# Column sums through TensorE with 128 moving columns, and constant products ahead of some of its waits

## The chip, the cores and the metric

The kernel runs on one core of a Trainium2 chip. The metric is the device time of one execution in microseconds (us). Before the change it is 2496.58 us, the median of three runs (2496.49 to 2502.85).

## What is computed

The reference is two residual networks one after the other, all in f32, on a sequence of 256 tokens and a context of 256, width 1024. The first has two layers. Each layer is three sublayers (a gated FFN, an attention, a gated FFN), and each sublayer normalises its input and its output:

```python
def _ffn_sublayer(h, mod, g_pre, g_post, w_in, w_out):
    shift, scale, gate = mod
    u = _modulate(_rmsnorm(h, g_pre), shift, scale)
    a, b = jnp.split(u @ w_in, 2, axis=-1)
    y = (jax.nn.silu(a) * b) @ w_out
    return h + MACARON_W * gate * _rmsnorm(y, g_post)
```

The attention of layer 0 is a differential one, that of layer 1 a neighbourhood one. The second network has two hybrid layers (latent attention, a gated delta rule, block attention side by side) behind one norm each, and a last norm.

## The kernel before, in words

Activations lie transposed: 128 of the 1024 features on the partitions, tokens along the free axis, in DC = 8 chunks. A weight product in f32 quality is three products of rounded halves (`product_step`, L914 to L916), with 128x128 weights and up to 512 moving columns. Weights come by DMA into a ring of two slots; ACT rounds them (L1601, `wh`), DVE makes the rest (L2095 or L2113, `wl`). Each engine has its own program, written out in order, and waits on counters; TensorE does nothing out of order over a wait.

The stages run in the order ffn00, da, ffn01, ffn10, na, ffn11, hy0, hy1. Between two stages lies what is called a seam here. Since features lie on partitions, a norm needs sums over partitions, and TensorE makes them: `stats` (L849) takes a 128x128 tile of squares as the stationary operand and one column of ones as the moving one (L855), so that column t of a PSUM bank holds the sums of 128 tokens. At a seam `postnorm` (L890) calls `stats` three times: for most of the sums, for the squares of the last chunk, and for two more sums of it. DVE reads them (L2158 and L2033 in `residual`, and L2172 on for the third), POOL takes the root (L1962), DVE rounds it into two parts (`two_parts`, L2029 and L2030) and signals `diag_ready`. Then `spread` (L859) multiplies the root's column, repeated along the free axis, with an identity (L865): it brings the root of each token to all partitions. There are two of these, one for the output's norm and one, after the second half of DVE's chain, for the next stage's input norm. DVE then scales the output and adds it to the residual (L2190, L2195), normalises chunk by chunk (L2071), ACT modulates and rounds (L1592, L1593), DVE makes the rest (L2080) and signals `u_ready`. TensorE takes the chunks as they come, in `together` (L926, three output banks, 9 matmuls per chunk) in the first network and in `pair` (L918, two banks, 6 matmuls per chunk) in the hybrids. The last layers (from na's output on) hold only 256 tokens, and their seams have half the tiles.

The same kind of sum stands in the heads of the differential attention (L1010) and in the hybrids (L1214, L1302, L1310, L1313). A hybrid also projects to a block of 8 gate columns; those products (L914 to L916) have 8 moving columns.

Of the kernel before, what the change touches and what calls it, by code (L numbers as in the profile page):

```python
# [14 lines left out]
P = 128  # L15
D = 1024
DC = D // P
CTX, SEQ = 256, 256
T = CTX + SEQ
# [151 lines left out]
def build(nc, A, out, const, tab_dram, rows_dram):  # L171
    with ExitStack() as ctx:
# [29 lines left out]
        half = sb("half", [P, 2, T])  # L202
# [25 lines left out]
        sqh = ada_buf[:, 256:256 + T]  # L228
# [59 lines left out]
        hsq = uv[:, 0, :, 0:SEQ]  # L288
# [50 lines left out]
        small_full = sem("small_full")  # L339
# [457 lines left out]
        ident, flip, ones, upto = c("ident"), c("flip"), c("ones"), c("upto")  # L797
# [6 lines left out]
        def _(pe):  # L804
# [3 lines left out]
            mm = nc.tensor.matmul  # L808
# [37 lines left out]
            def sbank():  # L846
                return bank(small, small_free)

            def stats(groups, nt):  # L849

                o = sbank()
                for g, parts in enumerate(groups):
                    for t in range(nt):
                        for k, a in enumerate(parts):
                            ins = mm(o[:, g * nt + t:g * nt + t + 1], a[:, t * P:t * P + P], ones[:, 0:1],  # L855
                                     start=(k == 0), stop=(k == len(parts) - 1))
                ins.then_inc(small_full, 1)

            def spread(n, o=None, full=small_full):  # L859

                pe.wait_ge(diag_ready, tl["diag"].up())
                o = sbank() if o is None else o
                for t in range(n // P):
                    for j in range(2):
                        ins = mm(o[:, t * P:t * P + P], column(j, t), identR[:, :], start=(j == 0), stop=(j == 1))  # L865
                ins.then_inc(full, 1)
# [17 lines left out]
            def prenorm():  # L884

                first_sums()
                last_sums()
                spread(SEQ)

            def postnorm(st, c0):  # L890

                total, last8 = triple(st, 0), triple(st, DC - 1)
                nt = (T - c0) // P
                pe.wait_ge(sum_ready, tl["sum"].up())
                stats([[total[:, a, c0:T]] for a in (0, 2, 1)], nt)
                pe.wait_ge(sq_ready, tl["sq"].up(DC))
                stats([[last8[:, 0, c0:T]]], nt)
                pe.wait_ge(p_ready, tl["p"].up())
                pe.wait_ge(sq2_ready, tl["sq2"].up(DC))
                stats([[last8[:, a, c0:T]] for a in (2, 1)], nt)  # L900
                spread(T - c0)
                spread(T - c0)

            def product3(o, parts):

# [11 lines left out]

            def pair(os, w, rhs, waits):  # L918

                for k in range(DC):  # L920
                    pe.wait_ge(u_ready, waits[k])
                    ins = [product_step(os[j], both(w, k, slice(j * P, j * P + P)), rhs(k), k == 0, k == DC - 1)
                           for j in range(2)]
                return ins

            def together(os, ws, rhs, waits, rhs2=None):  # L926

                for k in range(DC):
                    pe.wait_ge(u_ready, waits[k])
                    ins = [product_step(o, both(ws[j // 2], k, slice(j % 2 * P, j % 2 * P + P)), (rhs2 if j == 2 and rhs2 else rhs)(k),  # L930
                                        k == 0, k == DC - 1) for j, o in enumerate(os)]
                return ins
# [31 lines left out]
            def da_heads():  # L964
# [13 lines left out]
                os = [ga("unit", n) for n in range(-8, -5)]  # L978
# [4 lines left out]
                for n in DA_STEPS:  # L983
                    g, i = da_unit(n)
                    if i is not None:
                        if n >= -5 and i in (0, 2, 4):
                            w = weights((3 * g + i // 2) % 2, DC, 256)
                        if n >= -5:
                            o = ga("unit", n)
# [5 lines left out]
                        else:  # L995
                            t = i - 4
# [3 lines left out]
                        if j is not None:  # L1000
                            pe.wait_ge(qkv_ready, qkv0 + 4 * g + j + 1)
                            o = ga("rot", n)
                            mm(o[:, 0:SEQ], c("rot"), bigc[:, 8 * (j // 2) + 2 * g + j % 2, CTX:T],
                               start=True, stop=True).then_inc(ga_full, 1)
                    h = da_head(n, 3)
                    if h is not None:
                        pe.wait_ge(sq_ready, tl["sq"].up())
                        o = ga("stats", h)
                        for t in range(TT):
                            ins = mm(o[:, t:t + 1], sqh[:, t * P:t * P + P], ones[:, 0:1], start=True, stop=True)  # L1010
                        ins.then_inc(ga_full, 1)
                    h = da_head(n, 4)
                    if h is not None:
# [2 lines left out]
                    if 0 <= m < len(items):  # L1016
# [5 lines left out]
                        for j in range(2):  # L1022
                            ins = mm(banks[:, 2 + m % 2 * 2 + j, 0:nk], it["q"][j], it["k"][j], start=True, stop=True)  # L1023
                        ins.then_inc(sc_full, 1)
                    if 0 <= n < len(items):
# [3 lines left out]
                        for kt in range(items[n]["nk"] // P):  # L1029
                            ins = nc.tensor.transpose(psum[6][:, kt * P:kt * P + P], probn[:, n % 2, kt * P:kt * P + P],  # L1030
                                                      ident)
                        ins.then_inc(tr_full, 1)
                    m = n - 1
                    if 0 <= m < len(items):
# [8 lines left out]
                        for kt, v in enumerate(it["v"]):  # L1043
                            ins = mm(psum[7][:, it["cols"]:it["cols"] + P], v, probT[:, m % 2, kt, :],  # L1044
                                     start=(kt == 0), stop=(kt == len(it["v"]) - 1))
                        ins.then_inc(pv_done, 1)
                    if n == OUT_STEP:
# [3 lines left out]
                        os = [gbank() for j in range(2)]  # L1051
                    k = n - OUT_STEP
                    if 0 <= k < DC:
                        pe.wait_ge(on_ready, tl["on"].up())
                        for j in range(2):
                            ins = product_step(os[j], both(w, k, slice(j * P, j * P + P)), both(u2, k), k == 0, k == DC - 1)
# [93 lines left out]
            def hybrid(l):  # L1150
# [29 lines left out]
                for tok in HY_PE:  # L1180
                    kind, *at_ = tok
                    if kind == "W":
                        n, j = at_
# [12 lines left out]
                        o = w["o"]  # L1196
                        if n in (11, 14):
                            ins = product3(o[:, j * width:j * width + width],
                                           [(both(u2, k, slice(CTX + j * P, CTX + j * P + P)), both(w[n], k), None)
                                            for k in range(DC)])  # L1200
                        else:
                            a, e = {1: [(0, P), (64, 160)]}.get(n, [(0, P), (P, 2 * P)])[j]
                            ins = product3(o[0:e - a, j * SEQ:j * SEQ + SEQ],
                                           [(both(w[n], k, slice(a, e)), both(u2, k, slice(CTX, T)), None) for k in range(DC)])
                        if j:
                            ins.then_inc(hw_full, 1)
                    elif kind == "St":
                        g = at_[0]
                        pe.wait_ge(silu_set, last(l, HY_ACT, ("S", 3 + 2 * g), ("S", 4 + 2 * g)))
                        o = take(*tok)  # L1210
                        for c_ in range(4):
                            for t in range(2):
                                src = qsq[:, c_, t * P:t * P + P] if g == 0 else hsq[:, 4 + c_, t * P:t * P + P]
                                ins = mm(o[:, 2 * c_ + t:2 * c_ + t + 1], src, ones[:, 0:1], start=True, stop=True)  # L1214
                        ins.then_inc(hg_full, 1)
                    elif kind in ("Di", "Fd"):
                        _, _, d = hy_diag(tok)
                        pe.wait_ge(hd_ready, l * len(HY_DIAGS) + HY_DIAGS.index(tok) + 1)
                        o = take(*tok)
                        mm(o, ones, d, start=True, stop=True).then_inc(hg_full, 1)  # L1220
                    elif kind == "T":
                        src, t = at_
# [5 lines left out]
                    elif kind == "Cu":  # L1228
                        pe.wait_ge(gate_set, l + 1)
                        o = take(*tok)  # L1230
                        mm(o[:, 0:GN], upto, gs[:, 9, :], start=True, stop=True).then_inc(hg_full, 1)
                    elif kind == "Cb":
                        t = at_[0]
                        pe.wait_ge(gate_set, l + 1)
                        four(take(*tok), lambda h: [(gB[:, 4 * t + h, :], upto)])
                    elif kind == "KK":
                        t = at_[0]
                        pe.wait_ge(qk_ready, last(l, HY_DVE, ("Sc", 1, 0), ("Sc", 1, 1)))
                        four(take(*tok), lambda h: [(cvo[:, 4 + h, t * P:t * P + P], cvo[:, 4 + h, t * P:t * P + P])])
                    elif kind == "QK":  # L1240
                        t = at_[0]
                        pe.wait_ge(qk_ready, last(l, HY_DVE, ("Sc", 0, 0), ("Sc", 0, 1), ("Sc", 1, 0), ("Sc", 1, 1)))
                        four(take(*tok), lambda h: [(cvo[:, 4 + h, t * P:t * P + P], cvo[:, h, t * P:t * P + P])])
                    elif kind == "TL":
                        t = at_[0]
                        pe.wait_ge(low_ready, count(l, HY_DVE, "KK", t))
                        turned(take(*tok), lambda h: LT[:, 4 * t + h, :])
                    elif kind == "TY":
                        t = at_[0]
                        pe.wait_ge(ym_ready, count(l, HY_DVE, "TL", t))  # L1250
                        turned(take(*tok), lambda h: Ym[:, 4 * t + h, :])
                    elif kind == "L":
                        m, t = at_
# [6 lines left out]
                    elif kind == "P":  # L1260
                        m, t = at_
# [10 lines left out]
                    elif kind == "F":  # L1272
                        i = at_[0]
# [23 lines left out]
                    elif kind == "Fs":  # L1297
                        pe.wait_ge(f_ready, count(l, HY_ACT, "F", 6))
                        o = take(*tok)
                        for h in range(GH):  # L1300
                            for t in range(2):
                                ins = mm(o[:, 2 * h + t:2 * h + t + 1], hsq[:, h, t * P:t * P + P], ones[:, 0:1],  # L1302
                                         start=True, stop=True)
                        ins.then_inc(hg_full, 1)
                    elif kind == "Ms":
                        pe.wait_ge(we_done, last(l, HY_ACT, ("We", 0), ("We", 1)))
                        o = take(*tok)
                        for t in range(2):
                            for k in range(2):
                                mm(o[:, t:t + 1], half[:, 0, k * SEQ + t * P:k * SEQ + t * P + P], ones[:, 0:1],  # L1310
                                   start=(k == 0), stop=(k == 1))
                        for t in range(2):
                            ins = mm(o[:, 2 + t:3 + t], half[:, 1, t * P:t * P + P], ones[:, 0:1], start=True, stop=True)  # L1313
                        ins.then_inc(hg_full, 1)
                    elif kind == "Md":
                        _, _, d = hy_diag(tok)
                        pe.wait_ge(hd_ready, l * len(HY_DIAGS) + HY_DIAGS.index(tok) + 1)
                        o = take(*tok)
                        mm(o[:, 0:SEQ], ones, d[:, 0:SEQ], start=True, stop=True).then_inc(hg_full, 1)
                    elif kind == "Mq":  # L1320
# [3 lines left out]
                        o = take(*tok)  # L1324
                        for j in range(2):
                            h = 2 * p + j
                            for k in range(2):
                                ins = mm(o[0:MLA_QK, j * SEQ:j * SEQ + SEQ], wuq[:, k, h * MLA_QK:(h + 1) * MLA_QK],
                                         cq[:, k, :], start=(k == 0), stop=(k == 1))
                        ins.then_inc(hg_full, 1)  # L1330
                    elif kind == "Mk":
# [3 lines left out]
                        o = take(*tok)  # L1335
                        for j in range(2):
                            h = 2 * p + j
                            ins = mm(o[0:NOPE, j * SEQ:j * SEQ + SEQ], wukv[:, h * P:h * P + NOPE], ckv,
                                     start=True, stop=True)
                        ins.then_inc(hg_full, 1)  # L1340
                    elif kind == "Mv":
                        t = at_[0]
# [1377 lines left out]
```

## Time and profile before

| what | value |
|---|---|
| median of three runs | 2496.58 us |
| span of the profiled execution, first to last instruction | 2505.6 us |
| mean granted TensorE clock | 0.957 |
| busy: PE, DVE, ACT, POOL | 94%, 49%, 41%, 1% |
| share of the chain that ended last: PE, DVE, ACT | 80%, 9%, 4% |
| sums on TensorE at L855 | 288 records |
| sums elsewhere: L1010, L1214, L1302, L1310, L1313 | 64, 64, 32, 16, 8 records |
| spreads at L865 | 156 records |

PE is TensorE's matmuls, DVE VectorE, ACT ScalarE, POOL GpSimd. The granted clock is 1 at 2.4 GHz and 0.5 at 1.2 GHz. The profiled execution gives no time beside its span; the span is itself longer than the median of the timed runs, by 9 us.

### The profile page before, as it was taken

What the parts mean: (1) busy time and instruction counts of PE and PEld (TensorE: products, weight loads), DVE (VectorE), ACT (ScalarE), POOL (GpSimd) and SP (SyncE); (2) the same over time, 40 slices, a digit from 0 to 9 for tenths busy, and PEclk for the clock granted to TensorE, in tenths of its full rate; (3) what the DMA queues carried; (4) which work ended last, traced back from release to release, by engine and by line L of the source; (5) the groups of instructions that cost most, each with busy time, mean ns of one, the idle gap of its engine ahead of it and who ended that gap; (6) DMA issues with size and microseconds to landing.
All of it is one profiled execution on the core that took longest, in us unless ns stands there. A gap on an engine that the chain in (4) does not pass through costs nothing.

```text
span 2505.6 us, 41414 instructions
## 1 busy us (share of the span) xinstructions
PE 2363.2 (94%) x15342; PEld 2029.3 (81%) x15342; DVE 1239.4 (49%) x1709; ACT 1023.2 (41%) x1459; POOL 33.5 (1%) x35
## 2 busy tenths in 40 slices
PE   5999999999898999998999999899799989998998
PEld 5888888777677888887888878777699979988997
DVE  4332335755656322337332336655564576856665
ACT  4332224543455332235322224543564455344443
POOL 0000000000000000000000000000000000000000
PEclk8999999899998999998999999999899988999899
DMA  9553552322214544532323543421256543214221
GB/s 303 185 176 94 172 177 86 118 85 85 85 35 135 157 141 138 173 124 72 110 79 113 186 140 96 105 89 58 68 148 172 153 143 96 68 61 135 79 68 51
DMA packets 396899, 298.16 MB, mean 119 GB/s; under 512 B 10846, under 2 KB 358756, under 8 KB 396644
## 3 DMA queue, kind: packets, MB, share of 16 engines
q1 hardware_dynamic: 363274, 231.12, 31.3%
q10 hardware_dynamic: 33498, 65.35, 7.4%
q8 instruction: 80, 1.31, 0.2%
q14 instruction: 47, 0.39, 0.0%
HBM read 295.38 MB, written 1.06 MB: 118 GB/s over the span
## 4 chain that ended last, share of the span: by engine, by line
PE 80%; DVE 9%; ACT 4%; issue 3%; DMA 2%; SPq 1%; DVEq 0%; POOL 0%; ACTq 0%; POOLq 0%
PE banks L914 22%; PE banks L915 22%; PE banks L916 22%; PE banks L1172 3%; DVE wl L2095 3%; PE banks L819 2%; ACT wh L1601 2%; PE banks L855 1%; SPq L670 1%; DVE wl L2113 1%; PE banks L1023 1%; ACT uR L1592 1%; DMA scratch<-in_ada_w 1%; PE banks L1044 1%; ACT yT L1593 1%
## 5 line engine op out<-in xcount | busy, mean ns | idle before, releaser
L914 PE MATMUL banks<-uR,wh 128*128 128x512 f32 (+2 forms) x2368 | 837.2, 354 | 41.7 <-DVE uR L2080 25.7
L915 PE MATMUL banks<-uR,wh 128*128 128x512 f32 (+2 forms) x2368 | 822.9, 348 | 0.0
L916 PE MATMUL banks<-uR,wl 128*128 128x512 f32 (+2 forms) x2368 | 821.6, 347 | 0.0
L2095 DVE TENSOR_TENSOR wl<-wraw,wh 128x2048 fp32r<-128x2048 f32 (+2 forms) x214 | 453.1, 2117 | 426.2 <-ACTq L1541 421.4
L1601 ACT ACTIVATE wh<-wraw 128x2048 fp32r<-128x2048 f32 (+2 forms) x224 | 398.7, 1780 | 478.6 <-PE banks L916 448.9
L914 PEld LDWEIGHTS banks<-uR,wh 128*128 128x128 f32 (+1 forms) x2368 | 460.6, 194 | 105.2 <-issue 41.1
L916 PEld LDWEIGHTS banks<-uR,wl 128*128 128x128 f32 (+1 forms) x2368 | 459.9, 194 | 52.9
L915 PEld LDWEIGHTS banks<-uR,wh 128*128 128x128 f32 (+1 forms) x2368 | 460.7, 195 | 49.9 <-issue 0.5
L914 PE MATMUL banks<-gR,wh 128*128 128x512 f32 (+1 forms) x704 | 256.3, 364 | 4.2 <-DVEq L2001 4.1
L915 PE MATMUL banks<-gR,wh 128*128 128x512 f32 (+1 forms) x704 | 255.2, 363 | 0.0
L916 PE MATMUL banks<-gR,wl 128*128 128x512 f32 (+1 forms) x704 | 255.2, 362 | 0.0
L2638 DVE TENSOR_TENSOR half<-half,banks 128x512 f32<-128x512 f32 (+1 forms) x88 | 54.6, 621 | 403.4 <-PE banks L916 392.0
L914 PEld LDWEIGHTS banks<-gR,wh 128*128 128x128 f32 x704 | 132.8, 189 | 26.9 <-DVEq L2001 3.9
L916 PEld LDWEIGHTS banks<-gR,wl 128*128 128x128 f32 x704 | 132.8, 189 | 20.6
L915 PEld LDWEIGHTS banks<-gR,wh 128*128 128x128 f32 x704 | 132.8, 189 | 20.6
L1911 ACT ACTIVATE half<-banks 128x512 f32<-128x512 f32 (+1 forms) x88 | 48.0, 546 | 169.8 <-PE banks L916 141.4
L914 PE MATMUL banks<-wh,uR 128*128 128x256 f32 (+1 forms) x320 | 93.6, 293 | 2.2 <-DVEq L2001 2.2
L916 PE MATMUL banks<-wh,uR 128*128 128x256 f32 (+1 forms) x320 | 90.9, 284 | 0.0
L915 PE MATMUL banks<-wl,uR 128*128 128x256 f32 (+1 forms) x320 | 90.9, 284 | 0.0
L1921 ACT ACTIVATE yT<-banks 128x512 f32<-128x512 f32 (+1 forms) x32 | 17.4, 545 | 159.7 <-PE banks L916 159.7
L1592 ACT ACTIVATE uR<-yT,mod,coefA 128x256 fp32r<-128x256 f32 x88 | 52.1, 593 | 59.9 <-DVE yT L2071 59.9
L1172 PEld LDWEIGHTS banks<-scratch 128*128 128x128 f32 x560 | 66.5, 192 | 4.6 <-issue 2.3
(305 smaller groups left out, 2419.9 us busy)
## 6 DMA issues: line engine op xcount, KB each, us to landing
wraw<-in_ffn_w_in SPq DMA_DIRECT2D x176, 512.0 KB, 5.1
ada_buf<-in_ada_w ACTq DMA_DIRECT2D x27, 2048.0 KB, 8.4
wraw<-in_w_in SPq DMA_DIRECT2D x56, 512.0 KB, 4.6
wraw<-in_ffn_w_out SPq DMA_DIRECT2D x64, 384.0 KB, 4.0
wraw<-in_ffn_w_out SPq DMA_DIRECT2D x64, 320.0 KB, 3.7
wraw<-in_da_w_in SPq DMA_DIRECT2D x24, 512.0 KB, 4.6
wraw<-in_na_w_in SPq DMA_DIRECT2D x24, 512.0 KB, 4.5
yT<-in_ada_w ACTq DMA_DIRECT2D x4, 2048.0 KB, 8.6
```

What stands on the lines that cost most here:

```text
L670: sp.dma_start(dst, src).then_inc(w_in[s], 16)
L819: ins = mm(o[32 * j:32 * j + 32, 0:P], sc[:, k, :], w[:, k, j * P:j * P + P], start=(k == 0), stop=(k == DC - 1))
L855: ins = mm(o[:, g * nt + t:g * nt + t + 1], a[:, t * P:t * P + P], ones[:, 0:1], start=(k == 0), stop=(k == len(parts) - 1))
L914: mm(o, a[0], b[0], start=first, stop=False)
L915: mm(o, a[0], b[1], start=False, stop=False)
L916: return mm(o, a[1], b[0], start=False, stop=last)
L1172: ins = mm(o[:, h * P:h * P + P], a, b, start=(k == 0), stop=(k == len(parts) - 1))
L1592: A_(uR[:, 0, k, a], yT[:, k, a], ACT.Identity, **at_)
L1601: do(A_(wh[:, s, 0:n], wraw[:, s, 0:n], ACT.Copy), w_hi)
L1911: do(A_(half[:, s, 0:w], o[:, 0:w], ACT.Silu), silu_ready)
L2095: do(V.tensor_tensor(wl[:, s, 0:n], wraw[:, s, 0:n], wh[:, s, 0:n].bitcast(F32), ALU.subtract), w_lo)
L2638: do(V.tensor_tensor(half[:, s, 0:w], half[:, s, 0:w], o[:, 0:w], ALU.mult), free_a, free_b, gm_ready)
```

## The change

1. Every column sum has all 128 columns of ones as its moving operand. The result of tile i fills columns i to i+127 of the bank; the next tile's result overwrites from column i+1 on, so that the columns that are read hold what they held.
2. A helper `busy(o, n)` issues n products of the f32 identity with itself into a bank that the next product overwrites. It stands ahead of the wait for `diag_ready` in `spread` (7 at a hybrid's prenorm, 2 and 8 at the two spreads of `postnorm`, none in the attention heads) and ahead of the first wait for `u_ready` in `pair` and `together` (12). `spread` also takes its bank before that wait, not behind it.

```diff
+            def wide_sum(o, i):
+                return o[:, i:i + P]
+            def busy(o, n):
+                for _ in range(n):
+                    mm(o[:, 0:P], ident, ident, start=True, stop=True)
             def stats(groups, nt):
...
-                            ins = mm(o[:, g * nt + t:g * nt + t + 1], a[:, t * P:t * P + P], ones[:, 0:1],
+                            ins = mm(wide_sum(o, g * nt + t), a[:, t * P:t * P + P], ones,
                                      start=(k == 0), stop=(k == len(parts) - 1))
-            def spread(n, o=None, full=small_full):
+            def spread(n, o=None, full=small_full, fill=0):
+                o = sbank() if o is None else o
+                busy(o, fill)
                 pe.wait_ge(diag_ready, tl["diag"].up())
-                o = sbank() if o is None else o
...
             def prenorm():
                 first_sums()
                 last_sums()
-                spread(SEQ)
+                spread(SEQ, fill=7)
...
             def postnorm(st, c0):
...
-                spread(T - c0)
-                spread(T - c0)
+                spread(T - c0, fill=2)
+                spread(T - c0, fill=8)
...
             def pair(os, w, rhs, waits):
+                busy(os[0], 12)
                 for k in range(DC):
                     pe.wait_ge(u_ready, waits[k])
...
             def together(os, ws, rhs, waits, rhs2=None):
+                busy(os[0], 12)
                 for k in range(DC):
                     pe.wait_ge(u_ready, waits[k])
```

The sums at L1010, L1214, L1302, L1310 and L1313 change as L855 does.

## Rows read from the trace of the kernel before

**Rows 1.** The page: granted clock in 40 slices, in tenths.

```profile
PEclk8999999899998999998999999999899988999899
```

**Rows 2.** Windows at seam da to ffn01: length, busy us (count) by engine, PEclk, DMA.

```profile
751.00:758.90 7.90, 6.30 (x41) 5.37 (x39) 6.54 (x8) 5.18 (x8) 0.00 (x0) 1.00 0.47 133
758.90:779.40 20.50, 15.09 (x56) 13.45 (x56) 14.74 (x33) 8.46 (x17) 2.01 (x2) 0.50 0.00 1
```

**Rows 3.** Timeline of PE, same seam: start us, us, instruction, idle before and releaser.

```profile
756.14 7.94 PE L855 MATMUL banks<-cst,big 128*128 128x1 f32 x48 [1.60 <-DVEq L2139]
763.94 1.95 PE L865 MATMUL banks<-identR,rootR 128*128 128x128 f32 x8
767.50 1.97 PE L865 MATMUL banks<-identR,rootR 128*128 128x128 f32 x8 [1.61 <-DVEq L2001]
773.27 0.77 PE L914 MATMUL banks<-uR,wh 128*128 128x512 f32 x1 [3.81 <-DVE uR L2080]
...
790.54 0.39 PE L914 MATMUL banks<-uR,wh 128*128 128x512 f32 x1
...
792.61 0.48 PE L914 MATMUL banks<-uR,wh 128*128 128x512 f32 x1
```

**Rows 4.** Timeline of DVE, same seam.

```profile
760.71 0.16 DVE L2033 SCALAR_TENSOR_TENSOR stat<-banks,stat 128x4 f32<-128x4 f32 x1 [1.32 <-PE banks L855]
...
762.35 0.16 DVE L2030 TENSOR_TENSOR rootR<-stat,rootR 128x4 fp32r<-128x4 f32 x1
764.12 0.16 DVE L2172 TENSOR_TENSOR stat<-stat,banks 128x8 f32<-128x8 f32 x1 [1.61 <-PE banks L855]
...
768.74 0.68 DVE L2195 TENSOR_TENSOR hT<-hT,yT 128x512 f32<-128x512 f32 x1
769.53 0.69 DVE L2071 TENSOR_TENSOR yT<-hT,banks 128x512 f32<-128x512 f32 x1
...
788.72 0.69 DVE L2080 TENSOR_TENSOR uR<-yT,uR 128x512 fp32r<-128x512 f32 x1 [1.28 <-ACT yT L1593]
```

**Rows 5.** Timeline of PE elsewhere: 1 and 128 moving f32 columns, at either clock.

```profile
1160.01 3.63 PE L855 MATMUL banks<-cst,scratch 128*128 128x1 f32 x32
...
2111.32 1.05 PE L1172 MATMUL banks<-cst,scratch 128*128 128x128 f32 x8
...
2097.84 3.41 PE L1214 MATMUL banks<-cst,half 128*128 128x1 f32 x16
```

**Rows 6.** Timeline of DVE: its waits for sums at seams ffn00 to da, na to ffn11.

```profile
440.50 0.16 DVE L2033 SCALAR_TENSOR_TENSOR stat<-banks,stat 128x4 f32<-128x4 f32 x1 [1.08 <-PE banks L855]
...
1809.37 0.16 DVE L2158 TENSOR_SCALAR stat<-banks 128x2 f32<-128x2 f32 x1 [1.61 <-PE banks L855]
```

**Rows 7.** Timeline: last input chunk and end of first products, ffn00 to da.

```profile
468.69 0.69 DVE L2080 TENSOR_TENSOR uR<-yT,uR 128x512 fp32r<-128x512 f32 x1 [1.28 <-ACT yT L1593]
...
472.16 0.39 PE L914 MATMUL banks<-uR,wh 128*128 128x512 f32 x1
```

**Rows 8.** Timeline: the same at hy0 to hy1.

```profile
2276.38 1.00 DVE L2080 TENSOR_TENSOR uR<-yT,uR 128x256 fp32r<-128x256 f32 x2
...
2280.98 0.60 ACT L1735 ACTIVATE big<-banks 128x512 f32<-128x512 f32 x1 [4.06 <-PE banks L916]
```

**Rows 9.** Timeline of PE: first products of ffn00; last spread, first products of hy0.

```profile
50.93 0.47 PE L914 MATMUL banks<-uR,wh 128*128 128x512 f32 x1 [1.54 <-DVE uR L2080]
...
2034.16 1.11 PE L865 MATMUL banks<-identR,rootR 128*128 128x128 f32 x4 [4.96 <-DVEq L2001]
2037.42 0.55 PE L914 MATMUL banks<-uR,wh 128*128 128x256 f32 x1 [2.15 <-DVE uR L2080]
```

**Rows 10.** Line L2080 in 49 to 66: duration ns, first and last start us.

```profile
L2080 DVE TENSOR_TENSOR uR<-yT,uR x8: 691/693/693, 50.1 to 63.9; 128x512 fp32r<-128x512 f32 x8
```

**Rows 11.** Windows in hy0 and in the heads of the differential attention.

```profile
2100.30:2107.10 6.80, 6.80 (x33) 6.80 (x34) 4.58 (x8) 0.13 (x1) 1.63 (x1) 0.50 0.27 77
683.80:694.10 10.30, 8.67 (x34) 5.91 (x32) 5.59 (x13) 4.49 (x12) 0.10 (x1) 0.50 0.00 0
```

More of the change, by code:

```diff
@@ L1009, in da_heads @@
                         for t in range(TT):
-                            ins = mm(o[:, t:t + 1], sqh[:, t * P:t * P + P], ones[:, 0:1], start=True, stop=True)
+                            ins = mm(wide_sum(o, t), sqh[:, t * P:t * P + P], ones, start=True, stop=True)
                         ins.then_inc(ga_full, 1)
@@ L1213, in hybrid @@
                                 src = qsq[:, c_, t * P:t * P + P] if g == 0 else hsq[:, 4 + c_, t * P:t * P + P]
-                                ins = mm(o[:, 2 * c_ + t:2 * c_ + t + 1], src, ones[:, 0:1], start=True, stop=True)
+                                ins = mm(wide_sum(o, 2 * c_ + t), src, ones, start=True, stop=True)
                         ins.then_inc(hg_full, 1)
@@ L1301, in hybrid @@
                             for t in range(2):
-                                ins = mm(o[:, 2 * h + t:2 * h + t + 1], hsq[:, h, t * P:t * P + P], ones[:, 0:1],
-                                         start=True, stop=True)
+                                ins = mm(wide_sum(o, 2 * h + t), hsq[:, h, t * P:t * P + P], ones, start=True, stop=True)
                         ins.then_inc(hg_full, 1)
@@ L1309, in hybrid @@
                             for k in range(2):
-                                mm(o[:, t:t + 1], half[:, 0, k * SEQ + t * P:k * SEQ + t * P + P], ones[:, 0:1],
+                                mm(wide_sum(o, t), half[:, 0, k * SEQ + t * P:k * SEQ + t * P + P], ones,
                                    start=(k == 0), stop=(k == 1))
                         for t in range(2):
-                            ins = mm(o[:, 2 + t:3 + t], half[:, 1, t * P:t * P + P], ones[:, 0:1], start=True, stop=True)
+                            ins = mm(wide_sum(o, 2 + t), half[:, 1, t * P:t * P + P], ones, start=True, stop=True)
                         ins.then_inc(hg_full, 1)
```

## The prediction

> **What bounds the kernel now.** I read the page first: PE is busy 94% and carries 80% of the chain that ended last, so TensorE sets the time nearly everywhere, and the clock it is granted matters. The clock line [rows 1] is not even: it dips in a slice here and there, and the dips lie where two stages meet. Windows round one such seam show it [rows 2]: clock 1.00 (2.4 GHz) up to 758.9, 0.50 (1.2 GHz) for the next 20.5 us. The timeline of PE says what it did there [rows 3]: an idle 1.60 us, 48 records of one moving column, and the clock is down from 758.9; then two spreads with 1.6 us between them and 3.8 us of waiting for the first input. It comes back at 779.4, after 6 us of 512-column products on end; a product that took 0.77 us at 773.27 takes 0.39 at 790.54. DVE's timeline [rows 4] says who waits for whom inside.
>
> **The price of the wide sum.** A sum in f32 leaves two records (24 products, 48 records at the full seam). Thirty-two 1-column records take 3.63 us [rows 5]; less 0.25 for the last one's latency that is 3.38/31 = 0.11 us apart. Eight 128-column f32 records take 1.05; less 0.275, 0.775/7 = 0.11 apart. So both are paced by the weight load, and 127 more columns cost nothing but about 0.025 us behind the last record of a group: some 20 groups on the path, 0.5 us. The row of cold 1-column records gives (3.41-0.35)/15 = 0.20, in round 0.21 us apart. What widening brings is the same work at the same pace with the clock kept: L1172 runs at that pace at clock 1.
>
> The Trainium skill (TensorE: Matmul & The Clock Gate, Single matmul latency) has (398+N)/2.4 ns for a matmul at full clock: 53 ns more at 128 columns than at 1. By it the 20 groups would cost 1.1 us, an estimate from that page; the rows have half of that, and neither moves the sum.
>
> **Seam da to ffn01, worked out.** Here the sums are on the path twice. At 0.11 apart the 32nd record is out at 756.14 + 31 x 0.11 + 0.27 = 759.8, and DVE, which waited 1.32 us for it until 760.71 [rows 4], reads 0.8 earlier. The roots' pair then ends 1.8 later (762.51 less 760.71), at 761.7. The 48th record is out at 756.14 + 47 x 0.11 + 0.27 = 761.6 instead of 764.1. So L2172, which waited 1.61 us, starts at 761.85 instead of 764.12: 2.3 us, and all behind it moves by that, the second spread included. That spread itself halves from 1.97 to about 1.1, but this is worth only 0.1: DVE is busy with L2195 until 769.42 and takes the spread at 769.53.
> The first products ran cold for 6.1 us, which looks like 3 us. It is not. The chunks come at DVE's and ACT's pace, the last at 788.72 + 0.69 = 789.41, and nine records take 2.07 (790.54 to 792.61 [rows 3]). Had PE never been behind, it would end at 789.41 + 0.14 + 2.07 = 791.6; it ended at 792.6. So 1.0 is to be had. Together 3.4 us.
>
> **The other seams, the same way.** ffn00 to da: DVE waits 1.08 for the sums [rows 6], of which 0.95 go, and the spread gives 0.1; the end of the first products is 472.16 against 468.69 + 0.69 + 0.14 + 2.07 = 471.6 [rows 7], 0.6: 1.6 us. ffn01 to ffn10 has the clock for its first sums and DVE behind the third: 0.1 and 0.7, 0.8 us. ffn10 to na waits for each chunk already, 0.7 from the sums alone. These two repeat the patterns of rows 6 and 7. na to ffn11: PE stands idle 3.7 us before its sums and nothing is put there, so the clock falls as before, and comes back within the sums rather than in the products. Of the 1.6 us DVE waits [rows 6] little goes if cold, all if warm: 0 to 1.6, and 0.85 at the products' end: I take 1.3. ffn11 to hy0 waits for chunks: 0. hy0 to hy1: the last chunk is there at 2277.38, six narrow records take 0.7, so PE could be done at 2278.3, and ACT, which waited 4.06 us for it, started at 2280.98 [rows 8]: 2.5 us. Sum of the seams 10.3.
>
> **The fills.** 12 products are 24 records, 24 x 0.11 = 2.65 us; 8 are 1.8, 7 are 1.55, 2 are 0.45. Between the start of the second spread and the first input lie 773.27 - 767.50 = 5.8 us [rows 3], and the spread takes 0.9 of issue: covered, with 2 us over. The tightest is hy0, 3.26 us [rows 9] against 0.45 + 2.65 = 3.1: covered. 8 between the spreads: 3.56 us [rows 3], 0.9 + 1.8, covered even after the roots move. 2 may make a first spread late by 0.2, and nothing waits for it by then. Behind the fill in the queue stand the input's products alone. The exception is ffn00: it waited only 1.54 us [rows 9], 1.8 with the last record's latency, so the fill ends 0.9 late, and there PE does not catch up: chunks come (63.9-50.1)/7 = 1.97 apart [rows 10] and need 2.07. Cost 0.9. What it costs where the cover is gone: 24 records each time, 2.65 us. What the spread's bank, taken earlier, waits for was read long before: 0, at most 0.1 a seam.
>
> **Inside the stages.** In the hybrids 8-column products let the clock fall (they stay); then come four f32 records with 512 columns and the 16 sums of L1214. These ran cold [rows 5], and the clock was 0.50 up to 2107.1 [rows 11]. Before, it came back 6 us into the products behind the sums; with wide sums that kind of work begins some 7 us sooner, at the four records, and I take the clock to be back by 2100.3: PE is busy without a gap in that window (6.80 of 6.80), so half of it, 3.4 us, goes. hy1 repeats it (2332.4 to 2339.2): 6.8 together. Bounds 0 (the clock may come back by itself during the four records) and 9. In the differential heads a cold stretch of 10.3 us [rows 11] holds 8.67 of PE; its sums wide, I take 1.0, bounds 0 and 3.
>
> **Sum.** 10.3 + 6.8 + 1.0 - 0.9 - 0.5 = 16.7 us, on the profiled execution: 2505.6 - 16.7 = 2488.9. The timed median is 9 us below that span. Part of these 9 may be cold stretches that the timed runs did not have, above all those in the hybrids, whose place hangs on where a fall of the clock happens to lie. I take off a quarter: 12.6 us, **2484 us**.
>
> **The rivals.**
> (a) What is late next takes it all. The seams were laid out so that other work covers TensorE: the spread's 0.9 is hidden by 0.8, ffn10 to na waits for each chunk. If the hybrids' clock was back early in the timed runs and the seams give only the two sum waits, 0.95 + 2.3, and 0.7 + 1.0, less 0.9 and 0.5, 3.6 us remain: 2493. For it: DVE's places on the path [rows 4]. Against: hy1's 2.5 and the heads.
> (b) Slower: the fills run cold. 4 us stay idle between the spreads and behind them; if the clock falls in each, 24 records at 0.21 are 5.1 us, with a cold spread (1.7) 6.8 against 5.8 of room, 1.0 late at four seams; 5.1 + 0.85 against 3.26, 2.7 late at the three narrow ones; with 0.9 at the start 13.0: 2510. It decides where the fill outlasts the room and PE cannot make it up. Against: the chunks come (789.41-773.27+0.14)/7 = 2.3 apart [rows 3, 4] and need 2.07 at full clock, so PE wins 1.8 over seven, more than the 1.0; and a long cold fill brings the clock back before the products.
> (c) A wide record costs load and stream in turn. Then each of 472 sum records (288 at L855, 64 at L1010, 64 at L1214, 56 in the rest) takes 0.11 more: up to 50 us, 2547. Against it the 0.11 of L1172 [rows 5]. The Trainium skill (TensorE: Matmul & The Clock Gate, Part 3, What overlaps and what doesn't) says that a weight load overlaps a running matmul only when its row group differs; by that these full 128-row loads would stand in line. The rows decide against it.
>
> **Numbers.** Forecast 0.67, (a) 0.22, (b) 0.08, (c) 0.03. Faster by over 0.3% (7.5 us, about what a measurement can tell from none) 0.67, within 0.23, slower 0.10. Range 2472 to 2495: it takes in the full sum with hybrids at their upper bound, and (a).
>
> **What would show it.** Wide L855 still 48 records in 5.3 us at da to ffn01, L2172 there without its wait, clock 1.00 in 751 to 760; first products without a cold run; ffn00's first products 0.9 later; L1214's second group at 1.8 us instead of 3.4. If the clock still falls in the seams, the chunk pace should hide it; if the sums are 0.2 apart at full clock, (c) holds and the forecast is wrong.

## The result and the profile after

The changed kernel takes 2492.11 us, the median of ten runs (2487.54 to 2495.62), against 2498.35 us for the kernel before in ten runs (2496.49 to 2502.85). The ratio, from runs taken side by side, is 0.9972, with a 95% interval of 0.9962 to 0.9981: 7 us of 2498 (the two medians lie 6.2 us apart). A later series gave 0.9971 (0.9960 to 0.9982). The forecast was 12.6 us. The direction was as forecast and the time lies in the range, but the gain forecast was about twice the measured one.

The two profiled executions lie much further apart, 2505.6 and 2491.9 us, 13.7 us. That difference is the first thing to explain, because the sum of the prediction (16.7 us) was made against the first of them. The clock line of the page, and the same seam as in [rows 2], now look like this (windows: length, busy us and count of PE, PEld, DVE, ACT, POOL, then the granted clock):

```profile
PEclk9999999999999999999999999999899999999999
...
744.00:770.00 26.00, 22.05 (x148) 19.17 (x146) 21.04 (x38) 13.10 (x23) 2.02 (x2) 1.00 0.15 41
```

The window from 744 to 770 (seam da to ffn01) holds the sums, the spreads and the first input, and the clock is 1.00 throughout; before, it was 0.50 for 20.5 us from within the sums on. PE's timeline there, which answers [rows 3]:

```profile
750.51 5.62 PE L864 MATMUL banks<-cst,big 128*128 128x128 f32 x48 [1.60 <-DVEq L2150]
755.97 0.61 PE L856 MATMUL banks<-cst 128*128 128x128 f32 x4
756.33 1.09 PE L875 MATMUL banks<-identR,rootR 128*128 128x128 f32 x8
757.26 2.00 PE L856 MATMUL banks<-cst 128*128 128x128 f32 x16
759.72 1.11 PE L875 MATMUL banks<-identR,rootR 128*128 128x128 f32 x8 [0.46 <-DVEq L2012]
760.66 2.89 PE L856 MATMUL banks<-cst 128*128 128x128 f32 x24
765.40 0.50 PE L924 MATMUL banks<-uR,wh 128*128 128x512 f32 x1 [1.85 <-DVE uR L2091]
```

L864 are the sums, L856 the constant products, L875 the spreads. The 48 wide records take 5.62 us instead of 7.94: (5.62-0.27)/47 = 0.114 us apart, close to the one-column records at full clock (3.38/31 = 0.109 us, from [rows 5]). And DVE's side of it, which answers [rows 4]:

```profile
754.38 0.16 DVE L2044 SCALAR_TENSOR_TENSOR stat<-banks,stat 128x4 f32<-128x4 f32 x1 [0.53 <-PE banks L864]
...
756.34 0.16 DVE L2183 TENSOR_TENSOR stat<-stat,banks 128x8 f32<-128x8 f32 x1
...
760.96 0.68 DVE L2206 TENSOR_TENSOR hT<-hT,yT 128x512 f32<-128x512 f32 x1
761.75 0.69 DVE L2082 TENSOR_TENSOR yT<-hT,banks 128x512 f32<-128x512 f32 x1
```

L2183 (before L2172) has lost its wait of 1.61 us and stands 756.34 - 750.51 = 5.83 us behind the first sum instead of 7.98: 2.15 us, where the prediction had 2.3. Each spread is 0.9 us shorter, and L2082 still starts right behind L2206. That brought nothing: from L2183 to L2082 it is 761.75 - 756.34 = 5.41 us, and before it was 769.53 - 764.12 = 5.41 as well; the prediction had 0.1.

**Where along the kernel.** DVE executes the same 1709 instructions in the same order in all these kernels. So the start of one and the same instruction can be compared between two traces, and the difference says how far one trace is ahead at that point. Ten of them, against the profiled execution of before (us; negative is ahead), from the traces of the experiments below ("before again" and "changed again" are a second profiled execution of the same kernel; "sums alone" has no constant products):

| DVE instruction, start in before | before again | changed | changed again | sums alone | products alone | heads narrow | hybrids wide | gate wide |
|---|---|---|---|---|---|---|---|---|
| 246.7, in ffn00 | -0.6 | 0.2 | 2.8 | 0.3 | 1.6 | 0.5 | -0.3 | -0.2 |
| 474.7, start of da | -0.7 | -1.2 | 1.4 | -1.1 | 0.6 | -0.1 | -1.5 | -1.2 |
| 751.8, end of da | -1.8 | -5.6 | -2.1 | -5.4 | -0.5 | -1.1 | -4.1 | -4.1 |
| 793.5, in ffn01 | -0.2 | -8.6 | -5.1 | -8.4 | 1.4 | -4.1 | -2.5 | -7.0 |
| 1595.7, in na | -0.5 | -9.4 | -4.2 | -9.6 | 1.9 | -5.6 | -2.7 | -8.5 |
| 2069.4, in hy0 | -1.1 | -4.8 | -3.3 | -9.9 | 0.7 | -3.5 | -3.1 | -9.1 |
| 2149.8, in hy0 | -5.8 | -9.5 | -6.4 | -14.6 | -4.1 | -8.2 | -7.8 | -17.1 |
| 2272.0, start of hy1 | -4.8 | -8.3 | -6.3 | -13.5 | -3.2 | -7.2 | -9.2 | -15.8 |
| 2282.9, in hy1 | -4.4 | -10.6 | -8.6 | -13.3 | -5.6 | -6.9 | -9.4 | -15.4 |
| 2399.6, in hy1 | -9.1 | -13.7 | -11.8 | -18.0 | -5.7 | -11.6 | -12.4 | -23.4 |

Read the column "before again" first: an unchanged kernel is 4.7 us ahead of the profile that the prediction was made from within hy0 (2069 to 2150), and as much again within hy1 (2283 to 2400).

### The profile page after: what moved, and what is told of

The parts are those of the page before. It is cut to its first block, busy times and chain, and to the rows that moved or that the text cites. A ratio compares the mean times of both kernels' runs of the same rounds, so it can differ in the third digit from the quotient of the medians.

```text
span 2491.9 us, 42046 instructions
## 1 busy us (share of the span) xinstructions
PE 2369.0 (95%) x15668; PEld 2027.5 (81%) x15668; DVE 1239.5 (50%) x1709; ACT 1023.2 (41%) x1459; POOL 33.5 (1%) x35
## 4 chain that ended last, share of the span: by engine, by line
PE 79%; DVE 11%; ACT 4%; issue 3%; SPq 1%; DMA 1%; DVEq 0%; POOL 0%; ACTq 0%; POOLq 0%
PE banks L924 22%; PE banks L926 22%; PE banks L925 22%; DVE wl L2106 3%; PE banks L1184 3%; PE banks L819 2%; ACT wh L1612 2%; PE banks L864 1%; DVE wl L2124 1%; SPq L670 1%; DVE yT L2201 1%; PE banks L1035 1%; DVE uR L2091 1%; DMA ada_buf<-in_ada_w 1%; DVE hT L2206 1%
## 5 line engine op out<-in xcount | busy, mean ns | idle before, releaser
L924 PEld LDWEIGHTS banks<-uR,wh 128*128 128x128 f32 (+1 forms) x2368 | 452.9, 191 | 99.2 <-DVE uR L2091 24.0
L926 PEld LDWEIGHTS banks<-uR,wl 128*128 128x128 f32 (+1 forms) x2368 | 452.9, 191 | 52.6
L925 PEld LDWEIGHTS banks<-uR,wh 128*128 128x128 f32 (+1 forms) x2368 | 453.4, 191 | 48.7 <-issue 0.5
L925 PEld LDWEIGHTS banks<-gR,wh 128*128 128x128 f32 x704 | 133.6, 190 | 20.5
L2654 DVE TENSOR_TENSOR gR<-half,gR 128x512 f32 (+1 forms) x88 | 55.1, 626 | 30.5 <-DVE wl L2106 30.5
```

The source lines that it names most:

```text
L924: mm(o, a[0], b[0], start=first, stop=False)
L925: mm(o, a[0], b[1], start=False, stop=False)
L926: return mm(o, a[1], b[0], start=False, stop=last)
L2654: do(V.tensor_tensor(gR[:, 1, k, c0:T], half[:, s:s + 1, 0:w], gR[:, 0, k, c0:T].bitcast(F32), ALU.subtract), g_ready)
```

## The experiments

Each was timed in five rounds beside the kernel before.

**The kernel before, again (e0_control).** No edit.

> The kernel before, unchanged, measured against itself. Theory A: the profiled execution of before (span 2505.6, low clock for 216 us in all) was an unlucky one, 9 us above its usual span of 2496.5, and the 13.7 us between the two profiled executions hold some 6 us of that luck. Then this one's span is 2495 to 2501 and its ratio 1.000 within 0.001. Theory B: a profiled execution is always longer. Then the span is again near 2505.

2499.3 us, ratio 0.9994 (0.9984 to 1.0004), span 2497.3. Theory A. PE's timeline of it in hy0, and two windows there:

```profile
2094.53 1.91 PE L1220 MATMUL banks<-cst 128*128 128x512 f32 x2
2096.23 1.96 PE L1214 MATMUL banks<-cst,half 128*128 128x1 f32 x16
...
2089.60:2096.50 6.90, 6.90 (x23) 4.83 (x23) 1.36 (x5) 3.28 (x4) 0.00 (x0) 0.51 0.51 154
2096.50:2103.30 6.80, 6.80 (x59) 6.80 (x60) 4.91 (x7) 2.22 (x6) 1.64 (x1) 1.00 0.15 33
```

The clock is back by itself at 2096.5, at the end of the four 512-column records; L1214's one-column sums run at 1.96 us where the same line took 3.41 in [rows 5], and the stretch that stood at 0.50 up to 2107.1 in [rows 11] is at 1.00. So the cold stretch of [rows 11], on which my 6.8 us for the hybrids rested, belonged to that execution and not to the kernel.

**Wide sums without the constant products (e1_wide_only).**

```diff
-                for _ in range(n):
+                for _ in range(0):
                     mm(o[:, 0:P], ident, ident, start=True, stop=True)
```

> The changed kernel without the constant products (busy issues none), sums 128 wide. Theory W: the sums alone keep or bring back the clock where it is worth something (DVE's waits for sums at the seams, the heads, the hybrids), and the products ahead of the waits save next to nothing, since the first products of a stage are paced by their chunks. Then this is as fast as the whole change or 1 us faster (no late start in ffn00): 2490 to 2492, ratio 0.9965 to 0.9975. Theory F: the clock falls in the idle time between the spreads and ahead of the first input, and without the constant products half the gain goes: 2495, ratio 0.9985.

2490.09 us, ratio 0.9962 (0.9949 to 0.9975). Theory W: half of the change carries all of its gain, and F is out. The intervals of this and of the whole change overlap, so that it is faster than the whole is likely, not shown.

**Constant products without wide sums (e2_fills_only).**

```diff
-                return o[:, i:i + P]
+                return o[:, i:i + 1]
...
-                            ins = mm(wide_sum(o, g * nt + t), a[:, t * P:t * P + P], ones,
+                            ins = mm(wide_sum(o, g * nt + t), a[:, t * P:t * P + P], ones[:, 0:1],
```

and the same for the other sums.

> The changed kernel with sums one column wide again, constant products kept. Theory W: the clock still falls in the one-column sums and all of DVE's waits for them come back; only the ends of the first products move: ratio 0.9995 to 1.0005. Theory F: half the gain stays: 0.9985. In its trace the clock falls within the sums of the seams by either theory, and comes back within the constant products by F.

2502.93 us, ratio 1.0014 (1.0004 to 1.0025): 3.5 us slower than before, just outside what W allowed (up to 1.0005) and far from F. W had put the price of the products too low. At the seam da to ffn01 the sums are again on the path, DVE waits for all three groups, and the clock is down (the last row is a window within the 48 sums):

```profile
755.66 9.52 PE L864 MATMUL banks<-cst,big 128*128 128x1 f32 x47 [1.60 <-DVEq L2150]
...
760.30 0.16 DVE L2169 TENSOR_SCALAR stat<-banks 128x4 f32<-128x4 f32 x1 [2.58 <-PE banks L864]
762.01 0.16 DVE L2044 SCALAR_TENSOR_TENSOR stat<-banks,stat 128x4 f32<-128x4 f32 x1 [1.34 <-PE banks L864]
765.42 0.16 DVE L2183 TENSOR_TENSOR stat<-stat,banks 128x8 f32<-128x8 f32 x1 [1.61 <-PE banks L864]
...
756.40:764.90 8.50, 8.50 (x42) 8.50 (x41) 1.96 (x8) 2.18 (x3) 1.01 (x1) 0.50 0.01 3
```

Behind them the constant products are cold too, and the second spread comes late: DVE, which took it without a wait in [rows 4], now waits 1.08 us for it (at na to ffn11 1.32 us). This is rival (b) of the prediction, at work in a kernel whose sums are narrow:

```profile
767.85 3.07 PE L856 MATMUL banks<-cst 128*128 128x128 f32 x16
...
771.80 0.69 DVE L2082 TENSOR_TENSOR yT<-hT,banks 128x512 f32<-128x512 f32 x1 [1.08 <-PE banks L875]
```

**All but the constant products of ffn00 (e3_no_first_fill).**

```diff
-                busy(os[0], 12)
+                busy(os[0], 12 if waits[0] > 2 else 0)
```

in `together`.

> The changed kernel without the 12 constant products ahead of ffn00's first input; all others kept. In the trace of after ffn00's first products came late and the lag against before was 0.37 us at 68 us. By my prediction this takes 0.9 us off the whole change: 2491.2. By the rival it is absorbed by the DMA of the next ada block that lands at 73 us: no change at all, and the two traces meet at 75 us.

2491.63 us, ratio 0.9965 (0.9952 to 0.9977). Its trace stands 0.95 us ahead of the changed kernel's at 246.7, but 0.45 of this was there before the first products. The place itself says more: from 63.9 to 68.2, where ffn00's first products end, the changed kernel loses 1.15 us against before, this one 0.6 (its clock fell once more just ahead of them), and the eight others without constant products there 0.0 to 0.3. So the late start is real, about of the size forecast, and not absorbed by the DMA. In time it is inside the noise.

**The changed kernel again (e7_after_again).** No edit.

> The changed kernel, unchanged, beside the others of this call. Theory: ratio 0.997 to 0.9975 again, and 1 to 2 us behind the sums alone (0.9 of it ffn00's late start). Rival: its constant products cost nothing on the whole, and it stands level with the sums alone (0.9962).

2491.3 us, ratio 0.9971 (0.9960 to 0.9982), as the first time. Its trace shows what the start can cost. First the changed kernel's first profile, then this one's:

```profile
48.56 2.94 PE L856 MATMUL banks<-cst 128*128 128x128 f32 x24
51.26 0.48 PE L924 MATMUL banks<-uR,wh 128*128 128x512 f32 x1
```

```profile
50.16 4.00 PE L856 MATMUL banks<-cst 128*128 128x128 f32 x24
53.92 0.47 PE L924 MATMUL banks<-uR,wh 128*128 128x512 f32 x1
...
42.20:52.40 10.20, 8.33 (x116) 6.97 (x108) 4.37 (x9) 6.24 (x14) 0.00 (x0) 0.50 1.07 379
```

PE had stood idle for ada's weights and for ACT, and the clock was 0.50 up to 52.4. The 24 records took 4.00 us instead of 2.94, behind ada products that were late too. From 63.9 to 68.2 this trace loses 4.5 us, and that of the products alone 4.2. So with the constant products in ffn00 the start costs 1.2 to 4.5 us, not always 0.9.

**Narrow sums in the differential heads (e4_heads_narrow).** As the sums alone, with

```diff
-                            ins = mm(wide_sum(o, t), sqh[:, t * P:t * P + P], ones, start=True, stop=True)
+                            ins = mm(o[:, t:t + 1], sqh[:, t * P:t * P + P], ones[:, 0:1], start=True, stop=True)
```

> Wide sums, no constant products, but the sums in the differential heads (L1010 of before) one column wide again. The traces with wide sums went 3 to 4.5 us ahead of before between 474 and 700 us, where I had forecast 1.0. Theory: widening these 32 sums brings that, so here 3 us are lost against the sums alone: ratio 0.9974. Rival: the heads' cold stretches come and go by where a fall lands (the control gained 1.5 us there with narrow sums), and nothing is lost: 0.9962.

2493.85 us, ratio 0.9982 (0.9971 to 0.9993), against 0.9962 with the heads wide. That speaks for the theory (which had 0.9974), though the two intervals overlap a little. In the table, from 474.7 to 751.8, the eight traces with wide heads (the four shown and those of e3, e8, e9 and e10) gain 2.8 to 4.5 us, the four with narrow heads 1.0, 1.1, 1.1 and 2.6. The difference of the means, 3.7 and 1.4, is 2.3 us. One window each, first narrow (e4), then wide (e1), from the same point on, in L1042's products, one group behind the sums:

```profile
571.50:574.90 3.40, 3.40 (x13) 3.01 (x13) 2.08 (x6) 1.73 (x5) 0.77 (x1) 0.50 0.00 0
```

```profile
570.70:574.10 3.40, 3.40 (x20) 2.92 (x20) 2.14 (x6) 1.73 (x5) 0.82 (x1) 1.00 0.00 0
```

PE is busy all of the 3.4 us in both. Behind narrow sums the clock is 0.50 and it runs 13 matmuls, behind wide ones 20.

**Wide sums in the hybrids alone (e5_hybrids_wide).** As e4_heads_narrow, with the sums in `stats` narrow too.

> Wide sums in the hybrids alone (L1214, L1302, L1310, L1313 of before); seams and heads narrow; no constant products. My prediction gave the hybrids 6.8 us. Theory now: the four 512-column records ahead of L1214 usually bring the clock back by themselves, as in the control's trace, so the median gains 0 to 2 us: ratio 0.9992 to 1.000. Rival, the prediction's: 6.8 us, 0.9973.

2497.16 us, ratio 0.9994 (0.9983 to 1.0005): no change that can be told, and the prediction's 0.9973 is out. From 2069 to 2150 the control gains 4.7, this kernel 4.7 and the sums alone 4.7: widening adds nothing there. (In hy1, from 2283 to 2400, it is 4.7, 3.0 and 4.7.)

**The gate block wide as well (e6_gate_wide, e10_gate_again).** As the sums alone, and the 8-column products read 128 columns of their weight slot:

```diff
-                            ins = product3(o[:, j * width:j * width + width],
-                                           [(both(u2, k, slice(CTX + j * P, CTX + j * P + P)), both(w[n], k), None)
+                            m = P if n == 11 else width
+                            ins = product3(o[:, j * width:j * width + m],
+                                           [(both(u2, k, slice(CTX + j * P, CTX + j * P + P)),
+                                             [x[:, b % 2, k * width:k * width + m] for x in (wh, wl)], None)
                                             for k in range(DC)])
```

> Wide sums, no constant products, and the 8-column products of the hybrids' gate block given 128 moving columns of the weight slot (the columns beyond the 8 are overwritten or never read). These 96 records go at 0.11 us apart by the weight load either way. Theory: the clock no longer falls at 2081 and 2309, where it stood at 1.2 GHz for 6.8 us each in every trace so far; the work in it is without gaps, so 3.4 us each, 6 to 7 us: ratio 0.9935. Rival: what follows waits for DVE or ACT, which the earlier products do not move: under 2 us, 0.996.

> Wide sums and the wide gate block, no constant products: the kernel of e6_gate_wide again, beside the next two. Ratio 0.994 as there.

2482.8 us, ratio 0.9942 (0.9929 to 0.9955), and again 2482.57 us, ratio 0.9927 (0.9914 to 0.9939). Theory. Windows of the same stretch of hy0, with the 8-column block (e1) and with it wide (e6):

```profile
2070.00:2094.00 24.00, 24.00 (x169) 22.00 (x169) 13.64 (x27) 11.70 (x18) 1.64 (x1) 0.86 0.41 117
2080.60:2087.50 6.90, 6.90 (x22) 4.94 (x22) 1.04 (x4) 3.10 (x4) 0.00 (x0) 0.51 0.50 154
```

```profile
2070.00:2094.00 24.00, 24.00 (x194) 22.80 (x193) 15.75 (x31) 12.87 (x21) 1.64 (x1) 1.00 0.51 154
2077.90:2083.30 5.40, 5.40 (x51) 5.40 (x50) 2.01 (x2) 3.13 (x4) 0.00 (x0) 1.00 0.26 65
```

PE is busy all of the 24 us in both, and does 169 matmuls in one and 194 in the other. In the table this kernel gains 8.0 us from 2069 to 2150 against 4.7 for the sums alone, and 8.0 from 2283 to 2400 against 4.7: 3.3 each.

**With constant products at hy1's seam alone (e8_gate_hy1_fill).** As e10_gate_again; `busy` issues its products only at `prenorm`, which hy1 alone has, and at hy1's `pair`.

> As e10_gate_again, with the constant products at hy1's seam alone (7 ahead of the spread, 12 ahead of the first input). In all four traces with constant products the time from 2272 to 2283 went down by 2.2 to 2.7 us, in none without them. Theory: that place pays since ACT waits for the end of these first products, so 2.3 us: ratio 0.993. Rival: what is won there is lost by 2300 to 2350, and the ratio is 0.994.

2481.47 us, ratio 0.9923 (0.9910 to 0.9936), the fastest median of all, 1.1 us below e10_gate_again; the intervals overlap. The seam itself did what was expected. First the sums alone (e1), then this kernel:

```profile
2255.13 1.09 PE L875 MATMUL banks<-identR,rootR 128*128 128x128 f32 x4 [1.73 <-DVEq L2012]
...
2254.70:2264.90 10.20, 6.94 (x31) 6.81 (x32) 8.62 (x20) 3.31 (x8) 0.00 (x0) 0.50 0.34 104
```

```profile
2251.81 0.94 PE L856 MATMUL banks<-cst 128*128 128x128 f32 x7
2252.83 0.66 PE L875 MATMUL banks<-identR,rootR 128*128 128x128 f32 x4
2253.33 2.89 PE L856 MATMUL banks<-cst 128*128 128x128 f32 x24
...
2251.80:2262.00 10.20, 9.60 (x80) 9.22 (x79) 8.75 (x20) 3.56 (x9) 0.52 (x1) 1.00 0.35 105
```

The clock is at 1.00 instead of 0.50, and from 2272.0 to 2282.9 this trace goes 2.3 us ahead. Not all of it lasts: ahead of the last norm, from 2459 to 2480, this trace stays level with before while those of e6 and e10 gain 1.4 us, and at the end it is 1.2 us ahead of e6's and 1.9 of e10's. That fits the 1.1 us between the medians, which alone would settle nothing.

**With all constant products but ffn00's (e9_gate_most_fills).**

> As e10_gate_again, with all the constant products of the change but ffn00's. Theory: those at the other seams cover work that is paced by the chunks and give nothing, so this stands level with e8_gate_hy1_fill: 0.993. Rival: they are to blame for part of what the whole change lacks against the sums alone, and this is 1 us or more slower than e8_gate_hy1_fill: 0.9935 or more.

2481.91 us, ratio 0.9925 (0.9911 to 0.9939): level with e8 by the median, as the theory has it. The six other places move no median that can be told. But they widen the spread: its six runs lie between 2478.71 and 2487.84 us, 9.1 us, where the five of e6, of e8 and of e10 lie within 2.2 to 2.5.

## Why the prediction missed

**What held.** The wide sum is all but free: 0.114 us apart, rival (c) is out. (The formula that the prediction takes from the Trainium skill, TensorE: Matmul & The Clock Gate, Single matmul latency, is given there for a bf16 matmul; the records here are f32.) At da to ffn01 the waits of DVE went by 2.15 (2.3 forecast), and the stretch from 751.8 to 793.5 gave 3.0 us (3.4). That is against the one profile the prediction had. In the control, and in the two other traces with narrow sums at this seam, the clock fell some 2 us earlier in the program and the stretch was 1.6 to 1.9 us longer; against them the wide sums bring 4.6 to 4.9. ffn00 to da, 246.7 to 474.7, gave 1.4 (1.6), but the control gave 0.0 there and e5, with narrow sums, 1.2: this term is not shown to be the change's. ffn01 to ffn10 gave 0.6 (0.8), ffn10 to na 0.7 (0.7), read from the same comparison. hy0 to hy1 gave 2.3 from 2272.0 to 2282.9 (2.5). The spread's own shortening was hidden, and the first products were paced by their chunks: up to 1595.7 the first profile of the changed kernel and that of the sums alone stay within 0.3 us of each other. So products that keep the clock between the spreads and ahead of the input save no time in the seams of the first network beyond what the sums do.

**The first step that failed** is "Inside the stages": the 6.8 us for the hybrids. The mechanism that I wrote down as its lower bound, that the clock comes back by itself during the four 512-column records, is what mostly happens: the two other traces with narrow sums (the control and the products alone) hold four passes through a hybrid, three with the early return (4.7 us ahead of the profile of before) and one without (0.1, in hy1). The term can't be told from 0: e5 gave 0.9994, and 1.0 is within its interval. I had seen that the profile's span was 9 us above the timed median and took a quarter off the sum for it, 4.1 us. 8.0 of these 9 are the two stretches of the hybrids (4.7 and 4.7 in the table, less 1.4 that the control lost in between). Taking out the whole term leaves 16.7 - 6.8 = 9.9, still more than the 7 measured, so a second step must have failed.

**The second step that failed** is "The fills". By the prediction the constant products bring 2.5 us at hy1 and cost 0.9 at ffn00, 1.6 to the good. Measured, the whole change stands 2.3 to 2.5 us behind the sums alone (0.9972 and 0.9971 against 0.9962; the intervals overlap), and the products without wide sums made the kernel 3.5 us slower, which is clear of 1. The sums alone come out as their terms say: 10.3 less hy1's 2.5, plus 2.3 for the heads (next point), less 0.5, is 9.6 us, and e1 measured 9.5. That this is so close is partly luck, since single terms are off by a us and more. The products cost in three places. At ffn00 it was 1.2 to 4.5 us. In hy1, of the 2.3 us won, some 1.5 are lost again behind it: from 2282.9 to 2399.6 the two traces of the changed kernel and e3's gain 3.1 or 3.2 us where the sums alone gain 4.7. In the changed kernel's first trace the clock that falls in hy1's 8-column block stays down for 10.2 us, in the sums alone for 6.8, and the next window there is back at 0.99:

```profile
2311.40:2321.60 10.20, 10.20 (x38) 8.13 (x38) 2.28 (x7) 5.67 (x9) 0.00 (x0) 0.50 0.34 103
```

```profile
2309.30:2316.10 6.80, 6.80 (x23) 5.12 (x23) 0.83 (x2) 2.90 (x4) 0.00 (x0) 0.50 0.51 154
2316.10:2319.50 3.40, 3.40 (x29) 3.18 (x28) 2.17 (x7) 2.88 (x6) 0.79 (x1) 0.99 0.00 0
```

The third place is na and ffn11, below.

**The heads' term was too small**: 1.0 forecast, 2.3 by the means of the traces, and 5 us between the ratios of e1 and e4, with wide intervals. The upper bound of 3 was nearer than the value taken.

**na to ffn11 and what lies round it.** I gave 1.3. The clock fell in the idle time ahead of the sums, as said. But from 1595.7 to 2069.4 the changed kernel lost 4.6 us against the profile of before, where with the gate wide 0.6 were gained, with the sums alone 0.3, and with the heads narrow (no constant products at all) 2.1 lost. The waits in na are untouched by the change, and a fall of the clock lands differently in each execution. Here is the window of one such landing, in the changed kernel, and then the sums alone, where the clock fell some 5 us earlier in the program and was back after half the time:

```profile
1751.60:1758.50 6.90, 6.00 (x26) 3.63 (x26) 3.30 (x7) 2.57 (x6) 0.00 (x0) 0.51 0.01 2
```

```profile
1746.10:1749.50 3.40, 3.40 (x9) 1.63 (x9) 2.89 (x6) 1.56 (x4) 0.00 (x0) 0.50 0.56 175
1749.50:1756.40 6.90, 5.11 (x38) 3.27 (x36) 4.75 (x9) 3.71 (x9) 0.00 (x0) 1.00 0.19 66
```

The traces taken together point at the constant products. From 793.5 to 2069.4 the four with wide sums and constant products at these seams (both of the changed kernel, e3, e9) lose 3.8, 1.7, 7.2 and 5.0 us against the profile of before; of the five with wide sums and none there, e4 loses 0.5 and e1, e6, e8 and e10 gain 1.5 to 2.1. That sets them apart, but why a fall should land worse behind them is not shown: e2, which has them with narrow sums, gained 0.8, and all four profiles are of the longer runs of their kernels (e3's is the longest of seven), so that the typical cost is less. The timed runs say the same: 8.1, 8.4, 8.6 and 9.1 us between the fastest and the slowest of the first four, 2.2 to 3.2 for e1, e6, e8 and e10 (five or six runs each, as with e9's 9.1), and 7.6 for e4 in twelve.

**Rival (b)**, fills that run cold and outlast their room, did not come in the seams of the changed kernel, whose wide sums kept the clock ahead of them. It came at the start (4.5 us in the second profile), and with narrow sums in the seams too (DVE's new waits of 1.08 and 1.32 us in e2).

So the terms that came in are 1.4 + 3.0 + 0.6 + 0.7 + 2.3 of seams and 2.3 of heads, 10.3. What takes them down to 7 is the start, the 1.5 lost in hy1, and na and ffn11. Against that stands that the wide sums at da to ffn01 are worth more than one profile showed. The three costs differ from one execution to the next, and one or two profiles of a kernel don't give their typical sizes, so this sum is not closed.

## What to carry to other kernels

A narrow moving operand was no cheaper here than one of 128 columns (0.109 against 0.111 and 0.114 us a record): in both cases the 128x128 weight loads run without a gap. Where a kernel has such products, in sums and small projections alike, it is worth trying them wide and looking at the clock. Work put in front of a wait for the clock's sake pays only where someone waits for the end of what follows (here one seam of seven, and more than half of that was lost again), and costs most where it is cold itself. Measure the two halves of a change apart: here one carried all of the gain. Before a term is taken from a profile, hold the profile's span against the timed median: a term that is as large as the gap may be the gap.

## What the runs showed of the hardware

A busy PE can have the low clock. In e2's window from 756.4 to 764.9, all of it one-column sums, PE and its weight loads are busy 8.50 of 8.50 us, and the granted clock is 0.50; the same 48 sums with 128 moving columns, behind the same idle 1.60 us, run at 1.00 in the changed kernel. The gate block of the hybrids is the same case with 8 columns: the clock fell in it, in both layers, in all nine traces of kernels that had it narrow and in none of the four that had it wide, and widening it gave 3.3 us in each of the two.

A higher mean clock is no measure of time. It was 0.983 for the changed kernel at 2491.9 us, 0.973 for the sums alone at 2486.3, and 0.972 for e6 at 2480.9: the constant products raise it where nothing waits.
